# Interleaving the products of the high and low weight halves, and wide products for the last gate layer

## The diff under test

Three things. The gate layer w2_pg joins WIDE and UPPER: its activation halves are laid side by side, TensorE forms one 512-column and one 256-column product instead of three of 256, ScalarE copies the upper half of each chunk and VectorE adds the lower. In every layer the products with high and low weights alternate for each k, instead of all high and then all low. And a unit waits for its low half before its first product, instead of between the two groups.

```diff
--- before.py
+++ after.py
@@ -43,7 +43,7 @@
           ("w2_out", 16, 8, 128, 2, False), ("w_pq", 16, 8, 128, 2, False), ("w2_pp", 16, 2, 512, 1, False),
           ("w2_pg", 16, 8, 128, 2, False)]
 
-WIDE = ("w_out", "w_co", "w_up0", "w_down0", "w_up1", "w_down1", "w2_low", "w2_gr", "w2_ga", "w2_ao", "w2_out")
+WIDE = ("w_out", "w_co", "w_up0", "w_down0", "w_up1", "w_down1", "w2_low", "w2_gr", "w2_ga", "w2_ao", "w2_out", "w2_pg")
 LATE = ("w_ck", "w_out", "w2_ao", "w2_pg")
 
 
@@ -122,7 +122,7 @@
 
 HALF = counted([("attn", 5), ("ssm0", 2), ("ssm1", 2), ("ssm2", 2), ("ssm3", 2), ("q_norm", 4), ("kv_norm", 3)])
 RXN = {"mem": 1, "g_mix": 2, "g_cross": 3, "g_mlp": 4, "attn_norm": 5, "ffn_norm": 6, "ple_norm": 7}
-UPPER = counted([("w2_low", 11), ("w2_gr", 16), ("w2_ga", 16), ("w2_ao", 16)])
+UPPER = counted([("w2_low", 11), ("w2_gr", 16), ("w2_ga", 16), ("w2_ao", 16), ("w2_pg", 16)])
 NORMED = counted([(n, 16) for n in ("g_mix", "g_cross", "g_mlp", "attn_norm", "ffn_norm", "ple_norm")])
 
 
@@ -276,7 +276,7 @@
         mix_at = [4096 + 512 * c if c < 8 else 11008 + 512 * (c - 8) for c in range(16)]
         mix = [[BIGR[:, o + j:o + j + T] for o in mix_at] for j in (0, T)]
         mix_pair = [BIGR[:, o:o + 2 * T] for o in mix_at]
-        hg = [bigr(0, 16), bigr(4096, 16)]
+        hg, hg_pair = paired(BIGR[:, 0:8192])
         pin = [HS[:, 0, 2048:2560].rearrange("p (c t) -> p c t", t=T),
                HS[:, 0, 2560:3072].rearrange("p (c t) -> p c t", t=T)]
 
@@ -625,7 +625,7 @@
 
                 for u in range(L.unit0, L.unit0 + L.units):
                     block, part = L.order[u - L.unit0]
-                    pe.wait_ge(s_hi, u + 1)
+                    pe.wait_ge(s_lo, u + 1)
                     wh, wl = HL[:, u % NPAIR, 0, :], HL[:, u % NPAIR, 1, :]
                     for j in range(L.per):
                         c = block * L.per + j
@@ -633,30 +633,31 @@
                         if part == 0 and g >= 3:
                             pe.wait_ge(s_bank[g % 3], g // 3)
                         o = bank(L, c)[:, 0:L.cw if L.tokens else T]
-                        w = [slice(k * L.cw, k * L.cw + L.cw) if L.tokens else
-                             slice(k * L.cw + j * 128, k * L.cw + j * 128 + 128) for k in range(L.K)]
-                        t = slice(j * 128, j * 128 + 128)
-                        last = part == L.parts - 1
+                        both = bank(L, c)
                         for k in range(L.K):
                             x = src(part * L.K + k)
-                            first = part == 0 and k == 0
+                            first, last = part == 0 and k == 0, part == L.parts - 1 and k == L.K - 1
                             if L.wide:
-                                mm(bank(L, c), wh[:, w[k]], x, first, last and k == L.K - 1)
-                            elif L.tokens:
-                                mm(o, x[0][:, t], wh[:, w[k]], first, False)
-                                mm(o, x[1][:, t], wh[:, w[k]], False, False)
+                                w = slice(k * L.cw + j * 128, k * L.cw + j * 128 + 128)
+                                if last:
+                                    mm(o, wl[:, w], x[:, 0:T], False, False)
+                                    p = mm(both, wh[:, w], x, False, True)
+                                else:
+                                    mm(both, wh[:, w], x, first, False)
+                                    p = mm(o, wl[:, w], x[:, 0:T], False, False)
+                                continue
+                            xh, xl = x
+                            if L.tokens:
+                                w = slice(k * L.cw, k * L.cw + L.cw)
+                                xh, xl = xh[:, j * 128:j * 128 + 128], xl[:, j * 128:j * 128 + 128]
+                                mm(o, xh, wh[:, w], first, False)
+                                mm(o, xh, wl[:, w], False, False)
+                                p = mm(o, xl, wh[:, w], False, last)
                             else:
-                                mm(o, wh[:, w[k]], x[0], first, False)
-                                mm(o, wh[:, w[k]], x[1], False, False)
-                        pe.wait_ge(s_lo, u + 1)
-                        for k in range(L.K):
-                            x = src(part * L.K + k)
-                            if L.wide:
-                                p = mm(o, wl[:, w[k]], x[:, 0:T], False, last and k == L.K - 1)
-                            elif L.tokens:
-                                p = mm(o, x[0][:, t], wl[:, w[k]], False, last and k == L.K - 1)
-                            else:
-                                p = mm(o, wl[:, w[k]], x[0], False, last and k == L.K - 1)
+                                w = slice(k * L.cw + j * 128, k * L.cw + j * 128 + 128)
+                                mm(o, wh[:, w], xh, first, False)
+                                mm(o, wh[:, w], xl, False, False)
+                                p = mm(o, wl[:, w], xh, False, last)
                         p.then_inc(s_mm, 1)
                         if norm is not None and u == L.unit0:
                             norm()
@@ -670,11 +671,11 @@
             def normed(name):
                 def src(k):
                     pe.wait_ge(s_nlo, NORMED[name] + k + 1)
-                    return hn_of(name)[0][:, k, :], hn_of(name)[1][:, k, :]
+                    return hs[0][:, k, :], hs[1][:, k, :]
                 return src
 
             def normed_pairs(name):
-                return pairs(hs_pair, s_nlo, lambda k: NORMED[name] + k + 1)
+                return pairs(hg_pair if name == "ple_norm" else hs_pair, s_nlo, lambda k: NORMED[name] + k + 1)
 
             def listed(x, sem, count):
                 def src(k):
@@ -1227,7 +1228,7 @@
                 half_sum(1, 2)
                 half_sum(1, 3)
 
-            dense(L["w2_pg"], normed("ple_norm"), None, None, later_sums)
+            dense(L["w2_pg"], normed_pairs("ple_norm"), None, None, later_sums)
             pe.wait_ge(s_padd, PSQ["final"] + 15)
             pe.wait_ge(s_nfree, NORM["final"])
             mm(norm_bank[:, 0:T], con("ones"), NSUM[:, :], True, False)
@@ -1904,6 +1905,7 @@
             act(RX, PS[7][:, 0:T], ACT.Sqrt, (s_nfree, NORM["ple_norm"] + 1), bias=con("eps"), scale=1.0 / 2048)
 
             def evac_pg(c):
+                upper(L["w2_pg"], c)
                 bank_done(L["w2_pg"], c)
                 act(GT[:, :], GT[:, :], ACT.Sigmoid, (s_sig, c + 1))
                 if c == 15:
```

## The program it belongs to

```python
h = h + peer_ffn(rms_norm_2(h, ffn_norm[l]), ...)
gate = jax.nn.sigmoid(rms_norm_2(h, ple_norm[l]) @ w_ple_gate[l])   # 2048 x 2048
h = h + gate * (p[l] @ w_ple_proj[l])
return rms_norm_2(h, final_norm)
```

## Baseline

| | |
|---|---|
| time, median of 3 | 3728.11 us (3725.48 to 3728.95) |
| profiled execution | 3728.95 us, span 3727.2 us |
| PE busy | 3196.8 us (86%), 16750 products |
| PE weight loads busy | 2481.6 us (67%) |
| DVE busy | 2549.7 us (68%) |
| ACT busy | 1476.2 us (40%) |
| POOL busy | 889.5 us (24%) |
| chain that ended last | PE 57%, DMA 22%, DVE 11%, POOL 4%, ACT 3% |

### Its profile

One profiled execution on the slowest core, in us unless ns is written; L12 is line 12 of the kernel. 1 busy time (PEld: TensorE's weight loads), 2 busy tenths in 40 slices (PEclk: granted clock), 3 DMA queues, 4 the chain that ended last, 5 costly groups with the idle time before them and its releaser, 6 DMA issues.

```text
span 3727.2 us, 45094 instructions
## 1 busy us (share of the span) xinstructions
PE 3196.8 (86%) x16750; PEld 2481.6 (67%) x16750; DVE 2549.7 (68%) x3488; ACT 1476.2 (40%) x2192; POOL 889.5 (24%) x624
## 2 busy tenths in 40 slices
PE   8998999999999999999999998766666666666678
PEld 7777877888888889998998888522222232222248
DVE  6578866665566567875648767877777786555566
ACT  6455655653355444665546564301000010100125
POOL 2000010000000100000000021555655565666622
PEclk9999999999999999999999999988888888788899
DMA  6433343565555565555552557999999999999974
GB/s 213 158 123 118 110 157 125 181 193 192 183 191 192 187 210 174 168 188 187 181 183 90 176 184 279 379 421 421 421 422 422 421 421 422 422 421 421 422 279 162
DMA packets 187994, 952.34 MB, mean 256 GB/s; under 512 B 20992, under 2 KB 21120, under 8 KB 121984
## 3 DMA queue, kind: packets, MB, share of 16 engines
q0 software_dynamic: 73728, 536.90, 34.9%
q1 hardware_dynamic: 114048, 412.56, 33.9%
HBM read 947.29 MB, written 2.10 MB: 255 GB/s over the span
## 4 chain that ended last, share of the span: by engine, by line
PE 57%; DMA 22%; DVE 11%; POOL 4%; ACT 3%; issue 2%; DVEq 0%; ACTq 0%; SPq 0%; POOLq 0%
PE ps L611 57%; DMA HLF<-in_peer_v,CS 9%; DMA BIG<-in_peer_v,CS 6%; DMA HLF<-in_peer_u,CS 3%; DVE HL L1943 3%; POOL BIG L593 2%; DMA HF<-in_peer_v,CS 2%; POOL HLF L593 2%; DVE BIG L1947 1%; DVE BIG L1943 1%; DMA BIG<-in_peer_u,CS 1%; ACT HL L1259 1%; DVE BIG L1939 1%; DVE HLF L2645 0%; ACT TMP L1255 0%
## 5 line engine op out<-in xcount | busy, mean ns | idle before, releaser
L611 PE MATMUL ps<-HS,HL 128*128 128x256 f32 (+1 forms) x7904 | 1217.7, 311 | 4.8 <-DVE HS L1943 4.8
L611 PEld LDWEIGHTS ps<-HS,HL 128*128 128x128 f32 x7904 | 1098.4, 193 | 88.1 <-issue 7.9
L1943 DVE TENSOR_TENSOR HL<-RAW,HL 128x1024 fp32r<-128x1024 f32 (+1 forms) x772 | 950.4, 1231 | 255.6 <-ACT HL L1259 195.4
L1259 ACT CAST HL<-RAW 128x1024 fp32r<-128x1024 f32 (+1 forms) x772 | 806.2, 1044 | 499.1 <-PE ps L611 181.5
L611 PE MATMUL ps<-BIGR,HL 128*128 128x256 f32 (+1 forms) x5376 | 889.6, 320 | 14.2 <-ACT HL L1259 9.5
L611 PEld LDWEIGHTS ps<-BIGR,HL 128*128 128x128 f32 x5376 | 780.3, 192 | 92.8 <-issue 11.6
L611 PE MATMUL ps<-HLF,HF 128*128 128x512 f32 x740 | 400.1, 696 | 216.8 <-DMA HLF<-in_peer_v,CS 201.4
L611 PEld LDWEIGHTS ps<-HLF,HF 128*128 128x128 f32 x740 | 161.0, 226 | 453.3 <-issue 390.7
L611 PE MATMUL ps<-BIG,HF 128*128 128x512 f32 x592 | 315.1, 685 | 148.5 <-DMA BIG<-in_peer_v,CS 140.3
L2645 DVE CUSTOM_DVE_ANT_0 HLF<-HLF,BIG 128x2048 f32<-128x2048 f32 x120 | 275.2, 2293 | 182.8 <-DMA HLF<-in_peer_u,CS 177.9
L1255 ACT ACTIVATE HF<-CON,GA 128x128 f32<-128x128 f32 x192 | 77.1, 401 | 733.1 <-PE ps L611 646.1
(11 more groups left out here) (216 smaller groups left out, 2364.0 us busy)
## 6 DMA issues: line engine op xcount, KB each, us to landing
RAW<-in_w_up SPq DMA_DIRECT2D x128, 512.0 KB, 3.8
RAW<-in_w_down SPq DMA_DIRECT2D x128, 512.0 KB, 4.3
RAW<-in_w_out SPq DMA_DIRECT2D x64, 512.0 KB, 3.3
RAW<-in_w_qk SPq DMA_DIRECT2D x32, 512.0 KB, 3.3
RAW<-in_w_xbc SPq DMA_DIRECT2D x32, 512.0 KB, 3.3
RAW<-in_w_xr SPq DMA_DIRECT2D x32, 512.0 KB, 3.3
RAW<-in_w_yr SPq DMA_DIRECT2D x32, 512.0 KB, 3.4
RAW<-in_w_gr SPq DMA_DIRECT2D x32, 512.0 KB, 3.7
```

The source lines that it names most:

```text
L611: return e.matmul(o, l, r, start=start, stop=stop, skip_group_check=True)
L1259: s.done(e.copy(o, i), sig)
L1943: v.done(e.tensor_tensor(o, a, b, op), sig)
```

## On the chip

New time over old: 1.0052, so slower.

The kernel after takes 3747.29 us (3745.0 to 3747.91, 5 runs) against 3728.11 us (3725.48 to 3728.95): 1.0052 times as long, 95% interval 1.0039 to 1.0066, so about 19 us slower.

A forecast was written before the change was run, and what follows sets the result against it. It took the VectorE and ScalarE ring to pace the gate layer, with TensorE's product spacing elsewhere unchanged by order. Terms: 3728 + 9 (gate layer) + 1 (low-half waits) = 3738 us; predicted 3737 us, range 3722 to 3750.

The forecast's parts named there:

- a ring of VectorE and ScalarE: Gate layer: evacuation steps on both engines set the pace; added copy and addition make 5.3 us a chunk 6.1, plus 8.8 us.
- the 0.1 us that was to come back as slack: Gate layer: some 0.1 us of slack per chunk would offset part of the added 0.47 us copy and 0.43 us addition.
- Alternating should not alter TensorE's spacing: Outside the gate layer: spacing is about a product's columns plus a fixed gap, so reordering adds nothing.
- Low halves are made units ahead, plus 1 us: Outside the gate layer: the earlier wait finds low halves ready; plus 1 us allowed for places where they are not.
- The strongest way to the other side: Wide layers: alternation shortens some 3,500 pairs by 10 ns, 35 us back, about 3703 us; chance of faster 0.18.

## Looking back

### Why the prediction was right, with one term put at nothing

The forecast was 3737 us in a range of 3722 to 3750, with a chance of 0.50 for slower; measured were 3747.29 us, 0.52% slower (0.39 to 0.66). The direction was right, but the size was half of it: +9 was forecast and +19 measured. The main cause of the loss is two costs of like size: about 13 us from alternating wide (512-column) and narrow (256-column) products in the wide layers, and about 10 us from making the gate layer wide, which lengthens a chain of VectorE and ScalarE that sets the layer's pace, and the tail behind it. The forecast had 9 of the second and put the first at nothing. That the time still fell inside the range, by 3 us, is owed to the width of the range, not to the account.

- **The gate layer is paced by a ring of VectorE and ScalarE, and making it wide costs 8.8 us: right.** The ring is the chain of steps that each finished chunk goes through on the two engines, with the casts and splits of the weights to come between them; it begins with VectorE's scale. TensorE was busy throughout in this layer before the change, yet successive scales started 5.30 us apart while 48 products at 120 ns take 5.77 us. The ring was forecast at 6.1 us and measured 6.10 us. Counted from the square root ahead of the layer, the fourth scale came 4.0 us later than before (forecast 4), the fourteenth 11.9 (forecast 12), and the last 9.4 (forecast 8.8): before the change the last two scales had waited 1.12 and 3.97 us for TensorE, and that slack took back a part. With the wide gate alone the kernel took 10.3 us more (1.0028 times, 1.0018 to 1.0039) and its ring measured 6.09 us. Moving the same copy and addition to where the ring had an idle 0.83 us brought it to 5.69 us and the layer 3.7 us back. And while TensorE's granted clock was halved for 3.4 us in this layer, the scales kept their distances. So the ring, not TensorE, set the pace. Two small errors cancelled in the 6.1: the added copy took 0.37 us, not 0.47, and the 0.1 us that was to come back as slack did not.
- **The tail was left out.** After the last scale 0.87 us were added. With the slower ring TensorE had gaps (15.11 us of work in the last 16 of the gate layer), the granted clock fell from full to half (1.2 GHz) ahead of the last two products, and these took 1.22 us, not 0.70. With the ring shortened TensorE had no gap up to its last gate products, the clock stayed full, and they took 0.70 us. This is 0.52 of the 0.87 us. The other 0.35 lie between the start of the reciprocal and that of the first product with it (2.21 us against 1.86, and 2.21 in every kernel with the wide gate); what makes them is open.
- **"Alternating should not alter TensorE's spacing": wrong, and the main miss.** The forecast took a product's spacing as its columns plus a fixed gap, whatever stands next to it. In w_down1, where TensorE never waits, a chunk of 32 pairs takes 11.30 us when wide and narrow products alternate and 11.17 us when eight stand beside eight: 4 ns a pair. The wide layers other than the gate hold 3568 pairs. The 256 of w_out took no longer from the first wide product to the last (104.4 us against 104.6), so by an estimate 3312 x 3.9 ns = 12.9 us. The kernel with the new order but the old gate took 3740.17 us; with the same order except that wide layers were grouped, 3727.24 us: 12.9 us less, and 13.1 us less in the traces from the first load of w_up to the square root. That the first two figures agree to a tenth is chance, as each time is uncertain by some 4 us. The 13 and the 10 us add up to 4 us more than the 19 us of the whole, which the width of the intervals allows (0.39 to 0.66% is 15 to 25 us).
- **What the profile shows of the first layers.** In the profiled run the changed kernel was 5.4 us ahead when it loaded the first unit of the big wide layers, and lost 15.2 us from there to the gate layer. All five profiled kernels with alternation in the narrow layers were ahead here of all three without, by 3.5 us in the mean; the rest of the 5.4 is scatter. The earlier wait alone does not give this lead. Likely it is the third product for each k, which gives TensorE work while it waits for the first normed activations, but this was only argued. With alternation in the narrow layers alone the whole time did not fall (1.0003 times, 0.9994 to 1.0013), so no lasting gain is shown.
- **"Low halves are made units ahead, plus 1 us" for places where they are not: right as far as can be told.** With only the wait for the low half moved ahead of the unit, the kernel took 1.0005 times the time of before (0.9995 to 1.0015). One such place is the gate layer itself while it is narrow: TensorE waited there for low halves, 0.28 and 0.45 us, and the layer took 1.3 us longer. In the changed kernel the slower ring hides this.
- **The strongest way to the other side, that alternation shortens a pair by 10 ns, had the sign reversed.** But another order does shorten it a little: pairs in the order wide, wide, narrow, narrow were spaced 348.3 ns, against 349.1 in groups of eight.

What makes a pair 4 ns longer is not settled. It is not the earlier wait and not the number of switches, since groups of two, with four times the switches of groups of eight, are as fast as these. The trace shows that it is the wide products that stand further apart (236.0 against 230.1 ns), while the narrow ones are a little closer. Weight loads last 188 ns in the records, longer than the 115 to 120 ns between the starts of narrow products, so two loads overlap there. The Trainium skill, "TensorE: Matmul & The Clock Gate", section "Back-to-back issue gap", says that in a stream of loads and products the spacing is set by both, pipelined. The trace agrees in so far as columns alone (213 and 107 ns at the full 2.4 GHz) do not give the spacing; whether the loads or something else make the 4 ns, no run here tells.

### What to carry to other kernels

A TensorE that shows as busy throughout may still not set the pace: compare the distance between the last evacuation steps of successive tiles with the tile's product time, and if the former is shorter and VectorE and ScalarE follow each other without a wait for TensorE, what is added to the evacuation is added to the time, less what the last steps had waited for TensorE (here 0.8 us a chunk came to 9.4 us and not 12). When only the order of products changes, do not count it as free; read the start-to-start distance of each kind of product in each kind of neighbourhood, since 4 ns a pair over some 3300 pairs came to about 13 us here. Where a wide and a narrow product share a tile, grouping them, by two as well as by eight, was the faster order in these runs.

### What the runs showed of the hardware

- Products of 512 and of 256 columns on fp32r, start to start at full granted clock: 230.1 and 119.0 ns in runs of eight, 236.0 and 117.1 ns alternating, 233.1 and 115.2 ns in twos. The spacing depends on the neighbours, and not in proportion to the switches.
- TensorE's busy share is 100% in w_down1 in both kernels, although a chunk takes 1.1% longer after. The Trainium skill, "Perfetto Trace Analysis", section "Identifying the Most-Contended Engine", says that the matmuls' busy share is no good measure of how near TensorE is to its limit; by these rows, the trace agrees.
- Just before the last two products of the norm TensorE had idled 3.0 us after the change, 2.6 us before it and 3.5 us with the ring shortened. Their granted clock was half after the change, where TensorE had had short gaps in the gate layer (15.11 us of work in 16), and full in the other two, where it had had none (12.00 in 12, 15.00 in 15); they took 1.22 us at half clock and 0.70 us at full.
